# Long weight rows, single pieces at the end, three convolution taps on GpSimd, two value banks and a first gather in halves, in a two-block transformer with 16 experts

**Profiler page.** The page is one execution under the profiler, slowest core; times in us unless marked ns, Lnnn a source line. Parts: engine busy times, 40 slices in busy tenths (PEclk is TensorE's granted clock), DMA queues, the critical chain, the costliest instruction groups (busy, mean ns, idle before and its releaser), DMA issues.

```text
span 1918.8 us, 20289 instructions
## 1 busy us (share of the span) xinstructions
PE 1758.5 (92%) x8314; PEld 776.8 (40%) x8314; DVE 503.3 (26%) x1426; ACT 227.1 (12%) x442; POOL 23.6 (1%) x37
## 2 busy tenths in 40 slices
PE   9999999999999999988989889898898988989887
PEld 8544665543455433433333333333333333323332
DVE  2343373333562222112211122111221112211111
ACT  2331151001371200000000000000000000000000
POOL 0000001000000000000000000000000000000000
PEclk9999999999999999999999999999999999999999
DMA  7102110351117499999999999999999999999998
GB/s 250 56 2 88 44 45 0 108 160 44 49 41 331 190 407 429 431 431 429 429 431 432 429 429 432 431 429 430 432 430 429 431 432 429 429 431 432 429 428 337
DMA packets 55570, 598.52 MB, mean 312 GB/s; under 512 B 6808, under 2 KB 16152, under 8 KB 30312
## 3 DMA queue, kind: packets, MB, share of 16 engines
q1 hardware_dynamic: 55528, 597.93, 74.6%
HBM read 591.39 MB, written 2.10 MB: 309 GB/s over the span
## 4 chain that ended last, share of the span: by engine, by line
PE 48%; DMA 48%; DVE 1%; ACT 1%; issue 1%; SPq 0%; DVEq 0%; ACTq 0%
DMA arena<-in_w 47%; PE PS L1424 13%; PE PS L1971 9%; PE PS L2021 6%; PE PS L1857 3%; PE PS L1693 3%; PE PS L1612 2%; PE PS L1609 1%; PE PS L1786 1%; PE PS L2036 1%; PE PS L1934 1%; PE PS L1598 1%; PE PS L1841 1%; PE PS L1829 1%; PE PS L1492 1%
## 5 line engine op out<-in xcount | busy, mean ns | idle before, releaser
L1971 PE MATMUL PS<-arena 128*64 128x512 f32 (+1 forms) x3072 | 623.4, 560 | 104.7 <-DMA arena<-in_w 104.0
L1971 PEld LDWEIGHTS PS<-arena 128*64 128x64 f32 x3072 | 213.3, 137 | 509.0 <-issue 364.5
L2021 PE MATMUL PS<-arena 128*64 128x512 f32 x1408 | 320.4, 594 | 25.6 <-DMA arena<-in_w 13.3
L1424 PE MATMUL PS<-arena 128*128 128x512 f32 (+7 forms) x720 | 258.3, 516 | 0.5 <-DMA arena<-in_w_in 0.5
L2021 PEld LDWEIGHTS PS<-arena 128*64 128x64 f32 x1408 | 116.5, 137 | 219.7 <-issue 173.6
L1424 PEld LDWEIGHTS PS<-arena 128*128 128x128 f32 (+1 forms) x720 | 129.3, 187 | 119.5 <-issue 105.5
L1306 DVE TENSOR_SCALAR_CACHE_REDUCE arena<-PS,arena 128x128 f32<-128x128 f32 (+2 forms) x160 | 61.1, 427 | 271.3 <-PE PS L1895 271.3
L1393 DVE TENSOR_TENSOR arena<-arena,PS 128x1408 f32<-128x1408 f32 x16 | 25.9, 1621 | 335.0 <-PE PS L1971 335.0
L819 ACT ACTIVATE arena<-PS 128x1408 f32<-128x1408 f32 x16 | 21.5, 1343 | 734.4 <-PE PS L1971 734.4
L1402 DVE COPY arena<-PS 128x512 f32<-128x512 f32 x16 | 11.1, 691 | 327.0 <-PE PS L2021 327.0
L2036 PE MATMUL PS<-arena 64*128 64x512 f32 x256 | 75.5, 625 | 8.7 <-DVE arena L1385 7.9
(11 more groups left out here) (261 smaller groups left out, 1143.2 us busy)
## 6 DMA issues: line engine op xcount, KB each, us to landing
arena<-in_w SPq DMA_DIRECT2D x188, 2816.0 KB, 34.3
arena<-in_w_in SPq DMA_DIRECT2D x6, 2048.0 KB, 8.8
arena<-in_w SPq DMA_DIRECT2D x6, 1408.0 KB, 16.2
arena<-in_w_in SPq DMA_DIRECT2D x8, 1024.0 KB, 6.5
arena<-in_w_out SPq DMA_DIRECT2D x4, 2048.0 KB, 7.7
arena<-arena SPq DMA_DIRECT2D x64, 67.5 KB, 2.1
arena<-in_tab SPq DMA_DIRECT2D x1, 2304.0 KB
arena<-in_x SPq DMA_DIRECT2D x4, 512.0 KB, 6.6
```

The costliest lines, as they stand in the source:

```text
L1424: i = pe.matmul(dst, lhs(k), rhs(k), start=k == 0, stop=k == KD - 1)
L1971: i = pe.matmul(PS[64 * f:64 * f + 64, bank + c // 512, 0:w], XE[:, k, :], slot[:, f * FH + c:f * FH + c + w], start=k == 0, stop=k == KD ...
L2021: ins = pe.matmul(PS[64 * d:64 * d + 64, 6, :], HT[:, j, 64 * f:64 * f + 64], W2R[:, f, j, d * 512:(d + 1) * 512], start=f == 0 and j == 0 ...
```

**Starting point.**

- measured, median of 3 runs: 1919.92 us (1919.7 to 1919.97)
- profiled execution, own time: 1920.56 us
- span of its profile: 1918.8 us
- TensorE busy: 1758.5 us, 92%
- VectorE, ScalarE, GpSimd busy: 503.3, 227.1, 23.6 us
- granted TensorE clock: 0.999
- weight loads of the experts: 188 of 2816 KB, 34.3 us from issue to landing
- expert 0's first matmul: 655.19 us
- first wait for a weight load on the chain: 825.60 us
- the chain's repeat, one expert, after that: 80.4 us (1629.58 to 1710.00)
- last matmul of w2, first store issued, last store issued: 1908.9, 1911.66, 1915.24 us
- last six output pieces: VectorE adds: 5 in 3.08 us from 1911.76 us, after one at 1910.90 us

**Task.**

```python
def second_block(x, ...):
    h = rms_norm_2(x, norm1_g)
    z = jnp.einsum('bsd,dc->bsc', h, w_in)              # S = 512 tokens, D = 1024
    q, k, v = ...                                       # 8 heads of 64
    attn = ...                                          # three dilated windows, mixed
    conv = conformer_conv(a, b, conv_dw_w, conv_dw_b, conv_ln_g, conv_ln_b)
    x = x + jnp.einsum('bsc,cd->bsd', concat([attn, conv]), w_out)
    x = x + expert_choice_moe(rms_norm_2(x, norm2_g), w_router, w1, w3, w2)

def conformer_conv(a, b, dw_w, dw_b, ln_g, ln_b):
    u = a * jax.nn.sigmoid(b)                           # 512 channels
    u = depthwise_conv(u, dw_w, 31 taps, pad 15) + dw_b
    return jax.nn.silu(layer_norm(u, ln_g, ln_b))

def expert_choice_moe(h, w_router, w1, w3, w2):         # E = 16, d_ff = 2816, float32
    aff = jax.nn.softmax(h @ w_router)
    gate, idx = lax.top_k(aff.swapaxes(1, 2), 64)       # each expert takes 64 tokens
    xe = h[idx]
    ye = (jax.nn.silu(xe @ w1) * (xe @ w3)) @ w2        # per expert: 34.6 MB of weights
    return zeros.at[idx].add(ye * gate)
```

**Change tried.** Loads. From expert 3 on the twelve pairs of an expert are loaded in eight pieces, four of them of two pairs (rows of 45,056 bytes), each issued when both of its places are free. In the last expert the w2 weights come in ten pieces: seven single chunks, then 1280, 1024 and 512 columns, each with a wait of its own. Convolution: TensorE does seven of the eight tap groups; GpSimd does the last three taps and the bias, and VectorE adds the PSUM sum to them (ScalarE did the eviction with the bias before). Attention: the values of query tiles use PSUM banks 7 and 6 in turn. The gather of expert 0 is done in two halves in two banks; expert 0 starts with the first half and takes its first four pairs in the order 0, 2, 1, 3. At the end four of the eight output pieces are accumulated in PSUM and copied by ScalarE instead of two, and the last tile is stored in two halves.

```diff
+LONG = [(0, 1), (1, 3), (3, 4), (4, 5), (5, 7), (7, 8), (8, 10), (10, 12)]
+LONG_FROM = 3
+LAST_PARTS = [(q * FF, (q + 1) * FF) for q in range(7)] + [(7 * FF, 41 * 512), (41 * 512, 43 * 512), (43 * 512, 44 * 512)]
-LAST_BANK = [0, 7, 1, 2, 3, 4, 5, 6]
-LAST_ACT = [1, 4]
-LAST_DVE = [0, 2, 3, 5, 6, 7]
+LAST_BANK = [7, 2, 3, 4, 0, 5, 1, 6]
+LAST_ACT = [0, 2, 4, 6]
+LAST_DVE = [1, 3, 5, 7]
+FIRST_ORDER = [0, 2, 1, 3]
...
+            def long_loads(e, last_one):
+
+                for j, (a, b) in enumerate(LONG):
+                    at = place(a, False) % PAIRS * 2 * FF
+                    dst, src, n = A[:, at:at + (b - a) * 2 * FF], pair(e, a, b - a), (b - a) * 2 * FF
+                    sp.wait_ge(s["ring_used"], e * CHUNKS + 2 * b - SLOTS)
+                    if last_one and a == KD - 1:
+                        sp.dma_start(dst[:, 0:FF], src[:, 0:FF]).then_inc(long_in[j], 16)
+                        sp.dma_start(dst[:, FF:n], src[:, FF:n]).then_inc(half_in[0], 16)
+                        break
+                    sp.dma_start(dst, src).then_inc(long_in[j], 16)
+                for q, (a, b) in enumerate(LAST_PARTS if last_one else []):
+                    sp.wait_ge(s["ring_used"], e * CHUNKS + 2 * KD + min(q, 7) - SLOTS + 1)
+                    sp.dma_start(A[:, W2_AT + a:W2_AT + b], w2v[e, a // RH2][:, a % RH2:a % RH2 + b - a]).then_inc(tail_in[q][0], 16)
...
             expert_loads(0, True)
-            with sp.Fori(1, E - 1) as e:
+            with sp.Fori(1, LONG_FROM) as e:
                 expert_loads(e, False)
-            expert_loads(E - 1, False, True)
+            with sp.Fori(LONG_FROM, E - 1) as e:
+                long_loads(e, False)
+            long_loads(E - 1, True)
             for t in range(NT):
 
-                sp.wait_ge(s["sc_copy"], sum(n < 2 * t + 2 for n in LAST_ACT))
-                sp.wait_ge(s["sc_add"], (E - 1) * 2 * NT + sum(n < 2 * t + 2 for n in LAST_DVE))
-                sp.dma_start(out[t * P:(t + 1) * P, :], X[:, t, :]).then_inc(s["out_done"], 16)
+                for d0, d1 in [(0, 2)] if t < NT - 1 else [(0, 1), (1, 2)]:
+                    sp.wait_ge(s["sc_copy"], sum(n < 2 * t + d1 for n in LAST_ACT))
+                    sp.wait_ge(s["sc_add"], (E - 1) * 2 * NT + sum(n < 2 * t + d1 for n in LAST_DVE))
+                    sp.dma_start(out[t * P:(t + 1) * P, d0 * 512:d1 * 512], X[:, t, d0 * 512:d1 * 512]).then_inc(s["out_done"], 16)
...
+            for b in range(4):
+                gp.wait_ge(s["cu_done"], b + 1)
+                at = SH * (NQ - 1)
+                own(gp.tensor_scalar(CA[:, b, :], CU2[:, b, at:at + S], prm_c("dwt", 3 * b), prm_c("dwb", b), ALU.mult, ALU.add))
+                for j in range(1, 3):
+                    own(gp.tensor_scalar(LA, CU2[:, b, at + j:at + j + S], prm_c("dwt", 3 * b + j), None, ALU.mult))
+                    own.settle()
+                    i = gp.tensor_tensor(CA[:, b, :], CA[:, b, :], LA, ALU.add)
+                    if j == 1:
+                        own(i)
+                        own.settle()
+                i.then_inc(s["tap_done"], 1)
+                gp.wait_ge(s["tap_done"], b + 1)
...
-                if i < 4:
-                    conv_out(i)
...
-                act.activation(YT2[:, 0:4, t * P:(t + 1) * P], PS[:, 6, :].rearrange("p (j c) -> p j c", j=4), ACT.Copy)\
+                act.activation(YT2[:, 0:4, t * P:(t + 1) * P], PS[:, 7 - t % 2, :].rearrange("p (j c) -> p j c", j=4), ACT.Copy)\
...
+            def gather_copy(e, halves):
+
+                w = 512 // halves
+                for a in range(halves):
+                    act.wait_ge(s["gx_psum"], 2 * e + (a + 1) * (3 - halves))
+                    act.activation(XT[:, a * w:(a + 1) * w], PS[:, 7 - a, 0:w], ACT.Copy).then_inc(s["xt_ready"], 3 - halves)
...
+                if i < 4:
+                    dve.wait_ge(s["tap_done"], i + 1)
+                    dve.wait_ge(s["conv_psum"], i + 1)
+                    dve.tensor_tensor(CA[:, i, :], CA[:, i, :], PS[:, 2 + i % 2, :], ALU.add).then_inc(s["cv_done"], 1)
...
-                for q in range(NQ):
+                for q in range(NQ - 1):
...
-                if j == 0 and t >= 1:
-                    pe.wait_ge(s["yt2_evac"], t)
+                if j == 0 and t >= 2:
+                    pe.wait_ge(s["yt2_evac"], t - 1)
...
-                    pe.wait_ge(s["yt2_evac"], t + 1)
+                    pe.wait_ge(s["yt2_evac"], t + 1 if i else NT - 1)
...
+                for c in range(KD):
+                    n = c + (KD if third else 0)
+                    k = c if third or not first else 2 * FIRST_ORDER[c // 2] + c % 2
+                    if first and n == 4:
+                        pe.wait_ge(s["xe_ready"], 2)
...
+                            for q, (c0, _) in enumerate(LAST_PARTS if last_one else []):
+                                if c0 // 512 == 2 * FJ * f + at:
+                                    pe.wait_ge(*tail_in[q])
+                            if last_one and f == 1 and at in (0, 10):
+                                preload(LAST_ACT[2 + at // 10])
```

More of the change, by code:

```diff
@@ L88, in _prm_layout @@
     at = 0
-    for name, n in (("lnw", 8), ("qan", 2), ("kvan", 1), ("qn", 1), ("kn", 1), ("cw", 6), ("cb", 2), ("n1g", 8),
+    for name, n in (("dwt", 12), ("lnw", 8), ("qan", 2), ("kvan", 1), ("qn", 1), ("kn", 1), ("cw", 6), ("cb", 2), ("n1g", 8),
                     ("dw", 4 * NQ * SH), ("pat", CG_W), ("dwb", 4), ("lng", 4), ("lnb", 4), ("n2g", 8), ("n2x", 8),
@@ L314, in build @@
         ring_in = [sem(f"ring_in{i}") for i in range(PAIRS)]
-        tail_in = [sem(f"tail_in{i}") for i in range(3)]
+        long_in = [sem(f"long_in{j}") for j in range(len(LONG))]
         pre_in = [sem(f"pre_in{i}") for i in range(2)]
+        fills = [2 * LONG_FROM + (i == 0) - (i == PAIRS - 1) for i in range(PAIRS)]
+        tail_in = [(ring_in[i], 16 * fills[i] + 16) for i in range(PAIRS)] + [(pre_in[i], 32) for i in range(2)]
+        tail_in += [(long_in[j], (E - LONG_FROM) * 16) for j in (6, 7)]
+        half_in = (long_in[0], (E - LONG_FROM) * 16 + 16)
         def place(m, first):
@@ L419, in _, with pair @@
             w2v = w2.rearrange("e (h p j) d -> e h p (j d)", h=2, p=P)
-            def pair(e, m):
+            def pair(e, m, n=1):
                 if m < 4:
@@ L428, in pair, with expert_loads @@
                     w, at = w2v[e, (m - 8) // 2], m % 2
-                return w[:, at * 2 * FF:(at + 1) * 2 * FF]
-            def expert_loads(e, first, last_one=False):
+                return w[:, at * 2 * FF:(at + n) * 2 * FF]
+            def long_loads(e, last_one):
[11 more added lines that the diff above has]
+                    sp.dma_start(A[:, W2_AT + a:W2_AT + b], w2v[e, a // RH2][:, a % RH2:a % RH2 + b - a]).then_inc(tail_in[q][0], 16)
+            def expert_loads(e, first):
                 for m in range(CHUNKS // 2):
@@ L449, in expert_loads @@
                         sp.wait_ge(s["ring_used"], e * CHUNKS + 2 * m - SLOTS + 2)
[L450 to L458, removed]
+                    sp.dma_start(RING[i % PAIRS], pair(e, FIRST_ORDER[m] if first and m < 4 else m)).then_inc(ring_in[i % PAIRS], 16)
             expert_loads(0, True)
-            with sp.Fori(1, E - 1) as e:
+            with sp.Fori(1, LONG_FROM) as e:
                 expert_loads(e, False)
-            expert_loads(E - 1, False, True)
+            with sp.Fori(LONG_FROM, E - 1) as e:
+                long_loads(e, False)
+            long_loads(E - 1, True)
             for t in range(NT):
-                sp.wait_ge(s["sc_copy"], sum(n < 2 * t + 2 for n in LAST_ACT))
-                sp.wait_ge(s["sc_add"], (E - 1) * 2 * NT + sum(n < 2 * t + 2 for n in LAST_DVE))
-                sp.dma_start(out[t * P:(t + 1) * P, :], X[:, t, :]).then_inc(s["out_done"], 16)
-            sp.wait_ge(s["out_done"], 16 * NT)
+                for d0, d1 in [(0, 2)] if t < NT - 1 else [(0, 1), (1, 2)]:
+                    sp.wait_ge(s["sc_copy"], sum(n < 2 * t + d1 for n in LAST_ACT))
+                    sp.wait_ge(s["sc_add"], (E - 1) * 2 * NT + sum(n < 2 * t + d1 for n in LAST_DVE))
+                    sp.dma_start(out[t * P:(t + 1) * P, d0 * 512:d1 * 512], X[:, t, d0 * 512:d1 * 512]).then_inc(s["out_done"], 16)
+            sp.wait_ge(s["out_done"], 16 * (NT + 1))
         @block.gpsimd
@@ L714, in zT_out @@
                     .then_inc(s["zT_evac"], 1)
-            def conv_out(b):
-                act.wait_ge(s["conv_psum"], b + 1)
-                act.activation(CA[:, b, :], PS[:, 2 + b % 2, :], ACT.Identity, bias=prm_c("dwb", b)).then_inc(s["cv_done"], 1)
             for i in range(2 * NT):
@@ L745, in ln_exp @@
                     act.wait_ge(s["y2_done"], j - 1)
-                act.activation(SCB[j % 2], CA[:, j, :], ACT.Exp, scale=-1.0).then_inc(s["ly_exp"], 1)
+                act.activation(SCB[j % 2], CA[:, j, :], ACT.Exp, scale=-1.0).then_inc(s["sil_exp"], 1)
             def ln_sig(j):
```

(100 more changed lines are left out.)

8 lines of the change are left out of this document (2 added, 6 removed).

**Predicted.** From about 657 us on the weight stream was taken to set the end; -6.5 us before expert 0, -4.3 in the stream, -2.4 and -1.1 at the end sum to -14.3 us; with a little kept back, 1906.5 us, range 1899 to 1912.

**After the run.**

| | before | after |
|---|---|---|
| measured, median of 20 runs | 1919.74 us (1918.69 to 1920.99) | 1916.55 us (1914.91 to 1918.77) |
| span of the profiled execution | 1918.8 us | 1913.4 us |
| TensorE busy | 1758.5 us | 1766.7 us |
| GpSimd busy | 23.6 us | 49.2 us |
| granted TensorE clock, mean | 0.999 | 0.972 |

What follows compares the result with a forecast made beforehand.

Steps and rivals of the forecast that it cites:

- the queue could run dry: Weight stream, way to a slower kernel: 0.7 us lost at each of 4 x 12 long loads, +34 us, 1944 us; slower 0.03.
- Before expert 0: Convolution, attention and gather ahead of expert 0: together -6.5 us, handed on to the whole stream.
- The convolution: Convolution blocks before expert 0: TensorE keeps seven of eight tap groups, GpSimd taps and VectorE adds fit beside it, -3.5 us.
- The two value banks: Attention before expert 0: two banks remove three waits of 0.63 us for ScalarE's copy of values, -1.9 us.
- the halves of the gather: Between gather and expert 0: about half of 2.1 us of copy, transposes and scaling hides, -1.1 us.
- The longer rows: Weight stream: 32 fewer rows per engine and expert save 0.35 us, 12 to 13 times, -4.3 us; called the weakest term.
- The single pieces at the end: End of w2: only the last 512 columns are left after the last bytes, PE ends near 1906.4 us, -2.4 us.
- Copies, adds and the half store: Tail of the kernel: four copies and four adds instead of two and six, last store of half a tile, -1.1 us.

**Why the prediction was wrong: long loads in the last expert.**

The prediction summed three stretches: a path before expert 0 that gets shorter, a weight stream that gets cheaper by longer rows, and a tail behind the last bytes that gets shorter. It came to 1906.5 us with a range of 1899 to 1912; the kernel takes 1916.55 us.

**The main cause.** In the last expert pairs 5 and 6 of the weights come as one load. TensorE stands idle 7.6 us for it and then has three pairs of matmuls, the transposes and all of w2 before it: 41.9 us, against about 32 us in which the remaining weights arrive. From there TensorE sets the end, and what it starts late shows in the time: with other matmuls run past this landing, so that it began 5.9 us later still, the kernel took 1920.74 us, 4.2 us more, as the full clock gave back 1.4 us. With this one load split again and nothing else changed the kernel took 1910.39 us, 6.2 us less, and inside the predicted range. With this one load made long in the kernel before, and nothing else changed, it took 1923.57 against 1920.13 us: TensorE started w2 6.3 us later, and 3.2 us of that were taken up by the waits inside w2, which went away. The step of the prediction that failed is the one that treated the long rows as a matter of the stream's rate alone. It asked only whether the queue could run dry while a long load waits for its two places (it does not: the landings repeat every 80.1 us) and did not ask what TensorE does while two pairs land as one. The trace before could have told: from the landing of pair 6 at 1872.39 us to the end of w2 TensorE waited for loads only 0.55 and 1.34 us, so there was no room for a pair 5 that starts 6.7 us later.

In the other experts the same loads do no harm. TensorE needs about 70 us of the 80 us of an expert, so what it loses before a long load it makes good before the next: the landings repeat every 80.1 us.

**The clock is a smaller part of it.** The mean granted clock fell from 0.999 to 0.972, and it is tempting to blame that. Most of the lower clock lies in experts where it costs nothing: at 1220.69 us, for instance, 72 matmuls behind a long load took 17.14 us, and the landings still repeat every 80.1 us. Around the landing of this load it was at 0.55 on average in the slice from 1860 to 1865 us, which is mostly at 1.2 GHz, the lower of its two levels of 1.2 and 2.4 GHz. It fell during the 7.6 us without a matmul, which began at 1854.1 us: in slices of 1 us it is 1.00 to 1857, 0.50 from 1858 to 1864 and 1.00 from 1865 us on. The 72 matmuls that followed took 15.8 us, and 14.39 us when the idle time was filled with other matmuls and the clock stayed at 1.00; that kernel took 1915.31 us, 1.2 us less than the changed one. So about 1.2 of the 6.2 us are the clock, and 5 are the late start. The Trainium skill, "TensorE: Matmul & The Clock Gate", section "Part 1: The HAM clock gate", says that idleness is what puts the array's clock at half rate and activity what releases it; the trace agrees, with 0.50 at the end of the idle time and 1.00 in the slice from 1865 us on.

**Before expert 0: right in size, the last 0.4 us by luck.** Forecast 6.5 us, measured 6.5 (first expert matmul at 648.67 instead of 655.19 us). The convolution, from its first block to the end of the projections, gave 3.4 us (3.5 forecast): blocks of 6.22 instead of 7.07 us, and the taps on GpSimd and the adds on VectorE delayed nothing. The two value banks gave 1.5 us (1.9 forecast). All three waits of 0.63 us are gone, but a step of attention that had one was only 0.58 us longer than the others, and in the second half of attention each step now takes 3.28 instead of 3.23 us, for a reason that no view shows. The wait of 1.16 us for ScalarE at the end of attention was there before too (1.11 us), and the forecast counted on nothing from it. Of the other parts, the halves of the gather gave 1.2 us (1.1 forecast). The 0.4 us that is missing to 6.5 was there before the first convolution block (413.28 instead of 413.70 us) and comes from none of the parts as far as the traces show. In the profiles of the other runs with the same code up to there expert 0 starts at 647.7 to 648.3 us, so this term is known to about 1 us.

**The longer rows: right, and a little smaller.** Forecast 4.3 us, or 0.35 us per expert; measured 0.30 us per expert (80.1 against 80.4 us), and 3.8 us in the time when the long loads were given as two loads each and the waits left alone (1920.38 against 1916.55 us). That is 32 fewer rows per DMA engine and expert, so about 9 ns a row if it is all the rows; there are also four fewer loads per expert, and no run tells the two apart. The Trainium skill, "DMA: Bandwidth & Descriptors", section "Why small descriptors are slow (HBM only)", says that every descriptor costs some bytes and cycles whatever its size; the traces agree in direction (49,095 packets instead of 55,570) and put the saving at 0.4% of an expert, for rows that were already 22.5 KB.

**The single pieces at the end: too large.** Forecast 2.4 us. The prediction took w2 to be paced by its loads once it no longer waited for a whole half. Even with the long load split, where w2 waits for no load, TensorE needed 22.0 us for w2. Its matmuls alone take 19.1 us (measured where nothing else stood between them), and 2.2 us are the two extra preloads, which the change put into w2 and the prediction left at nothing. Against the kernel before, the last bytes came 10.0 us earlier (within 1895.5 instead of 1905.5 us, in windows of 0.5 us) and w2 ended 10.8 us earlier. That is 0.8 us, not 2.4: TensorE, not the last bytes, sets the end of w2. No run leaves the preloads out, so how much of the missing 1.6 us is theirs stays open.

**Copies, adds and the half store: nothing.** Forecast 1.1 us. From the end of w2 to the end of the span it takes 9.75 us, and 9.86 before. The last add ends 5.3 us after w2 instead of 5.9, but the four tiles are 2.1 MB, and at the 400 GB/s that the windows show they need 5 us from the first store on; the first store is issued 2.7 us after w2 in both kernels. With four stores instead of five, the time did not move either (1916.58 us).

So the sum for the kernel with the long load split is 6.5 + 3.6 + 0.8 + 0.1 = 11.0 us of span, and its span is 1907.9 us, 10.9 less than before; with the spread of 1 us in expert 0's start the agreement is partly chance. Of these the last expert's long load takes back 5.5 us in the profiled spans and 6.2 us in the medians.

**What to carry to other kernels.**

The larger load was a little cheaper per byte here (0.4%), and it lands later as a whole: in the steady part only the rate counts, but in the last iteration count what the compute engine still has to do after each landing and compare it with what is left to load. Where the first is the longer one, pieces must be small early enough, not only at the very end. And a tail that ends in stores is to be measured from the first store on, with all bytes behind it, before the adds in between are balanced.

**What the runs showed of the hardware.**

- Loads with rows of 45,056 instead of 22,528 bytes still gave something: 0.30 us in 80.4 us, with two thirds of the bytes in long rows. Fewer loads went with them.
- A matmul with 128x512 float32 operands stands in the trace as two records of 0.44 us each at the full clock; 16 of them took 14.0 us.
- The kernel with idle times of up to 7.6 us before its long loads spread more from run to run (standard deviation 1.03 us over 20 runs) than the kernel before (0.66 us; 0.79 and 0.72 us when it was measured again). The 72 matmuls behind the long load took 15.80 us in one profile and 17.37 us in another of the same code up to the stores, so part of the spread is how much of them falls under the lower clock; that this is all of it was not shown, as filling the one gap in the last expert left the deviation at 1.01 us.
